# RWKV-7 and conformer layers on eight cores: buffers moved apart and together, and the data type of the doubling tile

## The chip, the cores and the metric

One Trainium2 chip, all 8 of its cores. Every core runs the same program on its own share of the batch: two prompt sequences of 256 tokens (group "P") and one sample sequence of 1024 tokens (group "S"). The cores don't exchange anything. The metric is the device time of the slowest core, in microseconds (us).

## The reference

Two layers, each with a residual branch: RMS norm with a modulation computed from a condition vector, a mixer, an output product, a second RMS norm and a gate. Layer 0's mixer is a bidirectional RWKV-7, layer 1's a conformer convolution (gated input product, depthwise convolution of width 31, layer norm, second gate). D is 1024, 16 heads of 64. What costs most is the recurrence of layer 0, in both directions, with a state S of 64 x 64 per head:

```
def _wkv7_step(S, inp):
    w, r, kk, k, b, v = inp
    sa = jnp.einsum('dbhij,dbhj->dbhi', S, -kk)
    S = S * w[..., None, :] + sa[..., :, None] * b[..., None, :] + v[..., :, None] * k[..., None, :]
    o = jnp.einsum('dbhij,dbhj->dbhi', S, r)
    return S, o
...
    s_fin, o = lax.scan(_wkv7_step, s0.astype(f32), seqs)
```

The inputs of the recurrence come from `xs = h + centred_shift_delta(h) * mu` (the mean of the two neighbouring tokens less the token itself, scaled by channel), multiplied by four weights w_in, and from two low-rank products (LoRA) for decay and in-context rate.

## The kernel before

The program is a list of operations, each with an engine and with the tiles that it reads and writes (`Prog.op`, line 79 on). The engines run their own operations in the order of the list; between engines, semaphores are set wherever a tile (or a numbered region of it) was last written or is still to be read by another engine. So two uses of one buffer wait for each other, whether the data has to do with each other or not. Nearly all matmuls and element-wise operations are recorded by two helpers, `mm` (line 617) and `X` (line 620), so the profile gives them these lines, and tiles tell them apart.

Group S goes through layer 0 and layer 1, then group P. In layer 0, `phase1` normalizes and transposes the tokens into h_fm, `lora_stage` computes the low-rank inputs lw_fm and la_fm, and then come eight chunks of 128 channels (two heads each). For each chunk `proj_stage` makes r, k, v and the gate: `project` (lines 508 to 545) multiplies h_fm by the weights wr and by wpall (the weights times mu/2, made on POOL), ScalarE copies the second product into Bpad, a buffer with a zero column around each sequence, and POOL forms the shifted difference in tmpd, in three operations, and adds it to the first product in a fourth. The weights of the next chunk are loaded and multiplied on POOL ahead of `wkv_chunk`.

`wkv_chunk` runs the recurrence over tiles of 128 tokens, forward (d = 0) and backward (d = 1): eight tiles in S, four in P. In each tile it needs the inverse of a 128 x 128 triangular matrix per head. It gets it by doubling: the tile YPT[0] or YPT[1] holds for each head a power Y, the partial inverse P and the transpose of Y, 384 columns; levels 0 to 6 (NLEV = 7) multiply them with one another on TensorE, ScalarE copies the result from its bank into the other YPT, and VectorE adds the old P. Level 0 has two products of 128 columns per head, levels 1 to 4 one of 128 and one of 256, level 5 two of 128, level 6 one of 128. Between the levels the first pieces of the next tile are placed: five transposes after level 0, the decay products with LwT (true fp32, against cm, mEx and mEd) after level 1, ten small products of QRP and BK after level 4. After level 6 the tail applies the inverse (Tinv, the last P, read by TensorE from YPT[1]) and updates the state ST; then come the masks that fill YPT[0] for the next tile (`pm`), on VectorE and POOL. In the backward direction VectorE also adds into o_acc in the tail, ahead of the masks.

Other buffers of the change: cf["ta"], cf["tb"] and cf["ksum"] are work tiles of 1024 columns, used by `phase1`, `sigmoid`, `wkv_chunk`, `phase3` and layer 1. In layer 1, zpad, the padded input of the convolution, is a view of YPT; mean and inverse deviation of the layer norm lie in Bpad and tmpd. Layer 1 also has matmuls of the fp32 matrix of ones with out_fm and ta.

Of the kernel before, what the change touches and what calls it, by code (L numbers as in the profile page):

```python
# [327 lines left out]
def build(stage="full", dbg_shape=None):  # L328
# [263 lines left out]
    BK_2 = [P.sb([128, 256], F32R, name="BK%d" % i) for i in range(2)]  # L592
    QRP_2 = [P.sb([128, 320], F32R, name="QRP%d" % i) for i in range(2)]
    Zt_2 = [P.sb([128, 2, 128], F32R, name="Zt%d" % i) for i in range(2)]
    AM_2 = [P.sb([128, 2, 448], F32R, name="AM%d" % i, nreg=2) for i in range(2)]
    Kd_2 = [P.sb([128, 128], F32R, name="Kd%d" % i) for i in range(2)]
# [2 lines left out]
    WU = P.sb([128, 2, 128], F32R, name="WU", nreg=2)
    QMs = P.sb([64, 2, 192], F32R, name="QMs", nreg=2)  # L600
    ST = [P.sb([64, 2, 64], F32R, name="ST%d" % d) for d in range(2)]
    identR = P.sb([128, 128], F32R, name="identR")
# [505 lines left out]
```

How the kernel before makes its waits and increments, by code:

```python
        def run(engobj, lst, is_sp=False):  # L180
            for o in lst:
                for (s, v) in o.waits:
                    engobj.wait_ge(s, v)
                ins = o.fn(engobj)
                if o.signal:
                    ins.then_inc(semof(o), 16 if o.isdma else 1)
            if is_sp:
                for (s, v) in finals:
                    engobj.wait_ge(s, v)
```

## Time and profile before

| | |
|---|---|
| median of 2 runs | 7669.43 us (7660.41 to 7678.45) |
| the profiled execution's own time | 7654.2 us |
| its span on the profiled core (core 5) | 7652.6 us |
| spans of the eight cores | 7640.7 to 7652.6 us |
| mean granted TensorE clock of the cores | 0.604 to 0.609 |
| instructions on TensorE | 17704 matmuls, 17704 weight loads |
| busy: TensorE, weight loads, VectorE, ScalarE, GpSimd | 64%, 49%, 37%, 29%, 14% |

The profile is of one execution, on the slowest core. PE is TensorE's matmuls, PEld its weight loads, DVE VectorE, ACT ScalarE, POOL GpSimd. The granted clock is given as a share of full speed, 2.4 GHz; its lower level is 0.50, 1.2 GHz. The program's names stand for tiles: bank<-YPT is a matmul that reads YPT on both sides. A matmul in fp32r is printed as f32 too, only writes of other engines show fp32r. "xg" also stands for the eight chunk tiles r, k, v and so on, which are views of xg.

### The profile page before, as it was taken

The page shows a single profiled execution, that of the slowest core. Times are in us where ns is not written, and L with a number is a line of the kernel's source. Part 1 is how long each engine was busy: PE and PEld are TensorE (multiplying, and loading weights), DVE is VectorE, ACT ScalarE, POOL GpSimd, SP SyncE. Part 2 cuts the span into 40 slices and gives each one's busy share as a digit, 9 for nine tenths or more (in the row PEclk, how much of TensorE's full clock was granted, in tenths as well). Part 3 has the DMA queues.
Part 4 walks back from the last instruction along what each step waited for, and adds up shares of the span by engine and source line. Part 5 has one row for each costly group of instructions (what it writes and reads, how often), then busy time and mean ns, then how long its engine had stood idle before and what let it go on. Part 6 is the DMA issues. An engine that isn't in the chain of part 4 may idle for free.

```text
span 7652.6 us, 77448 instructions; the slowest of 8 cores (7640.7 to 7652.6 us)
## 1 busy us (share of the span) xinstructions
PE 4883.9 (64%) x17704; PEld 3712.0 (49%) x17704; DVE 2816.5 (37%) x6730; ACT 2232.8 (29%) x6243; POOL 1107.3 (14%) x1346
## 2 busy tenths in 40 slices
PE   8477676665776657767676576337666665766653
PEld 8355455554554545545455353225444544544442
DVE  0233332433333333333333334623333433333345
ACT  0243232332333323323233201123332322333311
POOL 0400202102002020020200100030221122021010
PEclk9755656556555555565555687665555555555576
DMA  4100000000000000000000211120000000000131
GB/s 156 35 1 1 12 1 2 11 1 12 1 1 12 1 12 1 1 12 1 1 1 1 55 33 19 33 54 2 12 13 7 7 13 13 1 13 1 34 55 44
DMA packets 161618, 131.84 MB, mean 17 GB/s; under 512 B 16160, under 2 KB 139936, under 8 KB 161184
## 3 DMA queue, kind: packets, MB, share of 16 engines
q0 software_dynamic: 127104, 78.13, 5.1%
q1 hardware_dynamic: 34080, 48.76, 2.0%
q8 instruction: 170, 2.79, 0.1%
q14 instruction: 264, 2.16, 0.1%
HBM read 119.53 MB, written 7.34 MB: 17 GB/s over the span
## 4 chain that ended last, share of the span: by engine, by line
PE 49%; DVE 22%; ACT 10%; issue 10%; POOL 6%; DMA 1%; DVEq 1%; ACTq 1%; SPq 0%; POOLq 0%
PE bank L617 42%; DVE ta L620 6%; ACT YPT L620 4%; DVE YPT L620 4%; DVE xg L620 3%; POOL tmpd L539 3%; PE bank L620 3%; PE bank L415 2%; PE bank L522 2%; ACT tb L620 2%; DVE tb L620 1%; DVE ksum L620 1%; POOL tmpd L536 1%; POOL xg L543 1%; DVE ta L555 1%
## 5 line engine op out<-in xcount | busy, mean ns | idle before, releaser
L617 PE MATMUL bank<-YPT 128*128 128x128 f32 (+1 forms) x4992 | 1550.7, 432 | 805.9 <-DVE YPT L620 354.1
L617 PEld LDWEIGHTS bank<-YPT 128*128 128x128 f32 x4992 | 1165.7, 296 | 1097.2 <-issue 1035.1
L620 ACT CAST YPT<-bank 128x384 fp32r<-128x384 f32 (+2 forms) x2688 | 1056.9, 404 | 1252.5 <-PE bank L617 1061.4
L620 DVE TENSOR_TENSOR YPT<-YPT 128x128 fp32r<-128x128 f32 x1920 | 558.4, 292 | 1907.5 <-ACT YPT L620 1857.1
L620 POOL TENSOR_TENSOR YPT<-YPT,ident 128x128 fp32r<-128x128 f32 x384 | 173.9, 453 | 3141.2 <-DVE YPT L620 3091.1
L620 PE MATMUL bank<-ident,xg 128*128 128x128 f32 x960 | 271.0, 427 | 380.9 <-DVE xg L620 380.9
L617 PE MATMUL bank<-ta,ones_blk 128*128 128x512 f32 x96 | 91.2, 1089 | 503.8 <-DVE ta L620 503.8
L620 PEld LDWEIGHTS bank<-ident,xg 128*128 128x128 f32 x960 | 175.3, 214 | 457.7 <-issue 457.7
L617 PE MATMUL bank<-QRP,BK 64*128 64x128 f32 x1536 | 303.5, 423 | 61.3 <-DVE QRP L620 61.3
L617 PE MATMUL bank<-TM,AM 128*128 128x64 f32 x768 | 298.5, 396 | 47.9 <-DVE YPT L620 39.4
L617 PEld LDWEIGHTS bank<-QRP,BK 64*128 64x128 f32 x1536 | 268.3, 315 | 103.0 <-issue 99.5
L617 PE MATMUL bank<-h_fm,wr 128*128 128x512 f32 x576 | 176.1, 467 | 192.6 <-DVE ksum L620 192.6
L617 PE MATMUL bank<-YPT,wpall 128*128 128x512 f32 x744 | 212.6, 452 | 124.9 <-DVE YPT L620 124.9
L617 PE MATMUL bank<-ST,QMs 64*128 64x64 f32 (+1 forms) x768 | 275.6, 359 | 22.8 <-ACT ST L620 22.8
L617 PEld LDWEIGHTS bank<-ta,ones_blk 128*128 128x128 f32 x96 | 26.8, 319 | 529.3 <-issue 529.3
L617 PEld LDWEIGHTS bank<-TM,AM 128*128 128x128 f32 x768 | 238.3, 311 | 89.2 <-issue 80.0
L617 PE MATMUL bank<-WU,AM 128*128 128x64 f32 (+1 forms) x768 | 281.5, 367 | 0.0
L620 DVE TENSOR_TENSOR o_acc<-o_acc,bank 128x64 f32<-128x64 f32 x192 | 42.4, 221 | 634.9 <-PE bank L617 634.9
L539 POOL TENSOR_TENSOR tmpd<-tmpd,Bpad 128x1025 f32<-128x1025 f32 (+1 forms) x136 | 249.3, 1833 | 20.1 <-POOL tmpd L539 0.9
L617 PEld LDWEIGHTS bank<-YPT,wpall 128*128 128x128 f32 x744 | 163.4, 222 | 173.8 <-issue 131.3
L522 PE MATMUL bank<-h_fm,wpall 128*128 128x512 f32 x816 | 214.5, 407 | 48.5 <-ACT Bpad L532 48.4
L617 PEld LDWEIGHTS bank<-h_fm,wr 128*128 128x128 f32 x576 | 128.1, 227 | 238.1 <-issue 209.7
(177 smaller groups left out, 8094.2 us busy)
## 6 DMA issues: line engine op xcount, KB each, us to landing
wr<-w_in POOLq DMA_DIRECT2D x64, 512.0 KB, 4.8
xg<-ada_w SPq DMA_DIRECT2D x12, 2048.0 KB, 8.0
wr<-cv_w_in POOLq DMA_DIRECT2D x48, 512.0 KB, 5.0
xg<-xin SPq DMA_DIRECT2D x24, 512.0 KB, 5.4
h_fm<-w_out POOLq DMA_DIRECT2D x2, 4096.0 KB, 16.3
h_fm<-cv_w_out POOLq DMA_DIRECT2D x2, 4096.0 KB, 16.7
y_out<-xg SPq DMA_DIRECT2D x12, 512.0 KB, 2.6
wr<-w1cat POOLq DMA_DIRECT2D x2, 512.0 KB, 12.1
```

Of the source, the lines that this page charges most:

```text
L415: P.op("pe", (lambda s_, cb, b4, kc: lambda e: e.matmul(banks[0][:, cb * 2:(cb + 1) * 2], s_[:, kc, b4 * 128:(b4 + 1) * 128], scond[:, kc, :],
L522: P.op("pe", (lambda bk, w, kc, b: lambda e: e.matmul(bk[:, :], w[:, kc, :], h_fm[:, kc, b * 512:(b + 1) * 512], start=(kc == 0), stop=(kc ...
L536: P.op("pool", lambda e: e.tensor_tensor(tmpd[:, 1:W - 1], Bpad[:, 0:W - 2], Bpad[:, 2:W], ALU.add), reads=toks(Bpad), writes=toks(tmpd))
L539: P.op("pool", lambda e: e.tensor_tensor(tmpd[:, 1:W - 1], tmpd[:, 1:W - 1], Bpad[:, 1:W - 1], ALU.subtract), reads=toks(Bpad, tmpd), writ ...
L543: P.op("pool", (lambda pos, L, po: lambda e: e.tensor_tensor(out_t[:, pos:pos + L], out_t[:, pos:pos + L], tmpd[:, po:po + L], ALU.add))(p ...
L555: P.op("dve", lambda e: e.reciprocal(out_ap, tmp_t[:, 0:Tg]), reads=toks(tmp_t), writes=toks(wr))
L617: P.op("pe", lambda e: e.matmul(out_ap, lhsT, rhs, start=start, stop=stop), reads=toks(rd), writes=toks(wr))
L620: P.op(eng, lambda e: getattr(e, meth)(*args, **kw), reads=toks(rd), writes=toks(wr))
```

## The change

- Two data types are chosen by environment variables when the program is built: WDT (float32r, or float32 if WKV_F32 is 1) for the tiles TM, BK, QRP, Zt, AM, Kd, WU, QMs, ST, identR, and YDT (float32, or float32r if WKV_YR is 1) for YPT. With no variable set, WDT is float32r, as these tiles were, and YDT is float32, where YPT was float32r.
- The last level of the doubling writes its inverse into a new tile TinvR, which the tail reads in place of YPT[1].
- zpad of layer 1 becomes a tile of its own.
- Bpad and tmpd go: they become other names for cf["ta"] and cf["tb"], which grow by four columns. `proj_stage` now zeroes the pad columns first, as `lora_stage` did (`zero_pads`).
- The layer norm's statistics in layer 1 go to lw_fm and la_fm.

```
+WDT = F32 if _os.environ.get('WKV_F32') == '1' else F32R
+YDT = F32R if _os.environ.get('WKV_YR') == '1' else F32
...
-    Bpad = P.sb([128, TG + 4], name="Bpad")
-    tmpd = P.sb([128, TG + 4], name="tmpd")
...
     for nm in ("ksum", "ta", "tb"):
-        cf[nm] = P.sb([128, TG], name=nm)
+        cf[nm] = P.sb([128, TG + 4], name=nm)
+    Bpad, tmpd = cf["ta"], cf["tb"]
...
-    def lora_stage(g):
+    def zero_pads(g):
         off, lens, cond, Tg, nt, nblk = ginfo(g)
         offs_, width_ = seq_pad_offsets(lens)
         for si_, L_ in enumerate(lens):
             for col in (offs_[si_] - 1, offs_[si_] + L_):
                 X("pool", "memset", Bpad[:, col:col + 1], 0.0, wr=[Bpad])
+
+    def lora_stage(g):
+        off, lens, cond, Tg, nt, nblk = ginfo(g)
+        zero_pads(g)
         load_w(0, Dr["w1cat"], 4)
...
     def proj_stage(g, e_idx, prefetch_next=None):
         off, lens, cond, Tg, nt, nblk = ginfo(g)
+        zero_pads(g)
...
-    YPTall = P.sb([128, 2, 2, 384], F32R, name="YPT", nreg=4)
+    YPTall = P.sb([128, 2, 2, 384], YDT, name="YPT", nreg=4)
...
+    TinvR = P.sb([128, 2, 128], WDT, name="TinvR", nreg=2)
+    zpad_t = P.sb([128, 16 * (64 + CK - 1)], F32R, name="zpad")
...
-                        X("dve", "tensor_tensor", nxt[:, hh, 128:256], bk[:, 128:256], cur[:, hh, 128:256].bitcast(F32), ALU.add, rd=[bk] + ct, wr=nt_)
+                        X("dve", "tensor_tensor", TinvR[:, hh, :], bk[:, 128:256], cur[:, hh, 128:256].bitcast(F32), ALU.add, rd=[bk] + ct, wr=TinvR.r(hh))
...
-                    mm(bk[:, 64:192], Tinv[:, hh, 128:256], Zt[:, hh, :], [Tinv.toks[hh], Zt], bk)
+                    mm(bk[:, 64:192], TinvR[:, hh, :], Zt[:, hh, :], TinvR.r(hh) + [Zt], bk)
...
-        zpad_w = Vw(YPTall[:, :, :, :].rearrange("p a b c -> p (a b c)")[:, 0:nseg * segw], YPTall.toks)
+        zpad_w = Vw(zpad_t[:, 0:nseg * segw], zpad_t.toks)
...
-            X("act", "activation", Bpad[:, sl], banks[0][:, :], AF.Identity, scale=1.0 / D, rd=[banks[0]], wr=[Bpad])
+            X("act", "activation", lw_fm[:, sl], banks[0][:, :], AF.Identity, scale=1.0 / D, rd=[banks[0]], wr=[lw_fm])
...
-            X("act", "activation", tmpd[:, sl], tb[:, sl], AF.Exp, scale=-0.5, rd=[tb], wr=[tmpd])
+            X("act", "activation", la_fm[:, sl], tb[:, sl], AF.Exp, scale=-0.5, rd=[tb], wr=[la_fm])
```

## Rows read from the trace of the kernel before

**Rows 1.** The page: granted clock in 40 slices, and the chain's shares by line.
```profile
PEclk9755656556555555565555687665555555555576
...
PE bank L617 42%; DVE ta L620 6%; ACT YPT L620 4%; DVE YPT L620 4%; DVE xg L620 3%; POOL tmpd L539 3%; PE bank L620 3%; PE bank L415 2%; PE bank L522 2%; ACT tb L620 2%; DVE tb L620 1%; DVE ksum L620 1%; POOL tmpd L536 1%; POOL xg L543 1%; 
```

**Rows 2.** Groups of TensorE by shape (count | busy, mean of one | idle before).
```profile
L617 PE MATMUL bank<-YPT 128*128 128x128 f32 x3456 | 1225.3, 412 | 805.9 <-DVE YPT L620 354.1 <-ACT YPT L620 199.1 <-POOL YPT L620 147.2
L617 PE MATMUL bank<-YPT 128*128 128x256 f32 x1536 | 699.8, 475 | 0.0
...
L617 PE MATMUL bank<-LwT,m_lt 128*128 128x128 f32 x384 | 118.7, 412 | 0.0
```

**Rows 3.** Timeline of TensorE, one forward step (start, duration, what [idle before]).
```profile
1013.26 1.28 PE L617 MATMUL bank<-YPT 128*128 128x128 f32 x4
1014.34 1.29 PE L620 MATMUL bank<-ident,xg 128*128 128x128 f32 x5
1015.39 1.26 PE L617 MATMUL bank<-YPT 128*128 128x128 f32 x4
...
1022.09 1.25 PE L617 MATMUL bank<-YPT 128*128 128x128 f32 x4 [0.79 <-ACT YPT L620]
1023.27 0.47 PE L617 MATMUL bank<-QRP,BK 64*128 64x128 f32 x1
...
1024.80 1.11 PE L617 MATMUL bank<-YPT 128*128 128x128 f32 x4
...
1027.76 0.79 PE L617 MATMUL bank<-TM,AM 128*128 128x64 f32 x2 [0.22 <-DVE YPT L620]
...
1029.99 0.39 PE L617 MATMUL bank<-AM,WU 128*64 128x192 f32 x1 [0.29 <-ACT WU L620]
...
1034.40 1.23 PE L617 MATMUL bank<-YPT 128*128 128x128 f32 x3
```

**Rows 4.** Timeline of TensorE, backward: two starts of level 0, and a tail's start.
```profile
1183.17 0.66 PE L617 MATMUL bank<-YPT 128*128 128x128 f32 x2 [1.67 <-POOL YPT L620]
...
1221.99 0.82 PE L617 MATMUL bank<-TM,AM 128*128 128x64 f32 x2 [0.18 <-DVE YPT L620]
...
1230.68 0.66 PE L617 MATMUL bank<-YPT 128*128 128x128 f32 x2 [1.67 <-POOL YPT L620]
```

**Rows 5.** Timeline of all engines, one wide level.
```profile
1020.10 1.20 PE L617 MATMUL bank<-YPT 128*128 128x128 f32 x4 [0.79 <-ACT YPT L620]
...
1020.96 0.96 ACT L620 CAST YPT<-bank 128x384 fp32r<-128x384 f32 x2 [1.08 <-DVE BK L620]
1021.54 0.29 DVE L620 TENSOR_TENSOR YPT<-YPT 128x128 fp32r<-128x128 f32 x1
```

**Rows 6.** Timeline of TensorE: a step's start, and two levels at clock 1.00.
```profile
908.78 1.39 PE L617 MATMUL bank<-YPT 128*128 128x128 f32 x4
...
915.79 0.78 PE L617 MATMUL bank<-YPT 128*128 128x128 f32 x4 [1.11 <-DVE YPT L620]
917.50 1.12 PE L617 MATMUL bank<-YPT 128*128 128x128 f32 x4 [0.93 <-DVE YPT L620]
```

**Rows 7.** Windows in layer 1's sums: span, busy (count) by engine, granted clock, DMA.
```profile
4692.20:4695.60 3.40, 3.40 (x5) 1.35 (x4) 0.69 (x1) 1.87 (x3) 0.00 (x0) 0.50 0.00 0
4696.30:4701.00 4.70, 4.70 (x12) 2.09 (x11) 0.00 (x0) 0.00 (x0) 0.00 (x0) 1.00 0.01 3
4697.00:4712.00 15.00, 10.54 (x22) 3.39 (x20) 0.00 (x0) 3.15 (x5) 0.00 (x0) 1.00 0.00 0
```

**Rows 8.** Windows, core 5, a projection stage of group S.
```profile
2785.00:2815.00 30.00, 25.93 (x99) 21.20 (x97) 0.00 (x0) 7.05 (x13) 26.68 (x13) 0.81 0.00 1
```

**Rows 9.** Timeline around the projections of a first and of a later chunk.
```profile
303.79 1.88 POOL L536 TENSOR_TENSOR tmpd<-Bpad 128x1025 f32<-128x1025 f32 x1
...
1294.35 0.69 DVE L620 TENSOR_TENSOR out_fm<-ta,xg 128x512 fp32r<-128x512 f32 x1
...
1299.36 1.90 POOL L536 TENSOR_TENSOR tmpd<-Bpad 128x1025 f32<-128x1025 f32 x1 [41.16 <-ACT Bpad L532]
```

More of the change, by code:

```diff
@@ L23 @@
 DEC_C = float(np.exp(-0.5))
+import os as _os
+WDT = F32 if _os.environ.get('WKV_F32') == '1' else F32R
+YDT = F32R if _os.environ.get('WKV_YR') == '1' else F32
 class Tok:
@@ L454, in build @@
     for nm in ("ksum", "ta", "tb"):
-        cf[nm] = P.sb([128, TG], name=nm)
+        cf[nm] = P.sb([128, TG + 4], name=nm)
+    Bpad, tmpd = cf["ta"], cf["tb"]
+    P.op("pool", lambda e: e.memset(Bpad[:], 0.0), writes=toks(Bpad))
+    P.op("pool", lambda e: e.memset(tmpd[:], 0.0), writes=toks(tmpd))
     xn_buf = [cf["tb"], cf["ksum"]]
@@ L587, in build @@
     dcol = P.sb([128, 8], name="dcol")
-    TM_2 = [P.sb([128, 4, 128], F32R, name="TM%d" % i) for i in range(2)]
+    TM_2 = [P.sb([128, 4, 128], WDT, name="TM%d" % i) for i in range(2)]
     LwT = P.sb([128, 128], name="LwT")
@@ L591, in build @@
     ET = P.sb([128, 256], name="ET")
[L592 to L596, printed above, removed]
-    YPTall = P.sb([128, 2, 2, 384], F32R, name="YPT", nreg=4)
-    YPT = [Vw(YPTall[:, i], YPTall.toks[2 * i:2 * i + 2]) for i in range(2)]
[L599 to L602, printed above, removed]
+    BK_2 = [P.sb([128, 256], WDT, name="BK%d" % i) for i in range(2)]
+    QRP_2 = [P.sb([128, 320], WDT, name="QRP%d" % i) for i in range(2)]
+    Zt_2 = [P.sb([128, 2, 128], WDT, name="Zt%d" % i) for i in range(2)]
+    AM_2 = [P.sb([128, 2, 448], WDT, name="AM%d" % i, nreg=2) for i in range(2)]
+    Kd_2 = [P.sb([128, 128], WDT, name="Kd%d" % i) for i in range(2)]
+    YPTall = P.sb([128, 2, 2, 384], YDT, name="YPT", nreg=4)
+    YPT = [Vw(YPTall[:, i], YPTall.toks[2 * i:2 * i + 2]) for i in range(2)]
+    WU = P.sb([128, 2, 128], WDT, name="WU", nreg=2)
+    TinvR = P.sb([128, 2, 128], WDT, name="TinvR", nreg=2)
+    zpad_t = P.sb([128, 16 * (64 + CK - 1)], F32R, name="zpad")
+    QMs = P.sb([64, 2, 192], WDT, name="QMs", nreg=2)
+    ST = [P.sb([64, 2, 64], WDT, name="ST%d" % d) for d in range(2)]
+    identR = P.sb([128, 128], WDT, name="identR")
     P.op("dve", lambda e: e.tensor_copy(identR[:], C["ident"][:]), reads=toks(C["ident"]), writes=toks(identR))
@@ L899, in phase3 @@
                 X("dve", "scalar_tensor_tensor", tb[:, sl], bk[:, :], rs3[:, 0:1], ta[:, sl], ALU.mult, ALU.mult, rd=[bk, rs3, ta], wr=[tb])
-            X("pool", "tensor_tensor", xg[:, ti, :], xg[:, ti, :], tb[:, :], ALU.add, rd=xg.r(ti) + [tb], wr=xg.r(ti))
+            X("pool", "tensor_tensor", xg[:, ti, :], xg[:, ti, :], tb[:, 0:D], ALU.add, rd=xg.r(ti) + [tb], wr=xg.r(ti))
             if final:
@@ L987, in layer1 @@
                 mm(banks[1][:, :], ones[:, :], ta[:, hs], [ones, ta], banks[1], start=(kc == 0), stop=(kc == KC - 1))
-            X("act", "activation", Bpad[:, sl], banks[0][:, :], AF.Identity, scale=1.0 / D, rd=[banks[0]], wr=[Bpad])
-            X("dve", "tensor_tensor", tb[:, sl], Bpad[:, sl], Bpad[:, sl], ALU.mult, rd=[Bpad], wr=[tb])
+            X("act", "activation", lw_fm[:, sl], banks[0][:, :], AF.Identity, scale=1.0 / D, rd=[banks[0]], wr=[lw_fm])
+            X("dve", "tensor_tensor", tb[:, sl], lw_fm[:, sl], lw_fm[:, sl], ALU.mult, rd=[lw_fm], wr=[tb])
             X("dve", "scalar_tensor_tensor", tb[:, sl], banks[1][:, :], 1.0 / D, tb[:, sl], ALU.mult, ALU.subtract, rd=[banks[1], tb], wr=[tb])
             X("act", "activation", tb[:, sl], tb[:, sl], AF.Ln, bias=eps_cols["ln"][:], rd=[tb, eps_cols["ln"]], wr=[tb])
-            X("act", "activation", tmpd[:, sl], tb[:, sl], AF.Exp, scale=-0.5, rd=[tb], wr=[tmpd])
+            X("act", "activation", la_fm[:, sl], tb[:, sl], AF.Exp, scale=-0.5, rd=[tb], wr=[la_fm])
         load_w_plain(0, cw[:, 2 * D:2 * D + 128])
@@ L1005, in layer1 @@
                 X("dve", "tensor_tensor", ksum[:, sl], ksum[:, sl], bk[:, :], ALU.mult, rd=[ksum, bk], wr=[ksum])
-            X("dve", "tensor_tensor", ta[:, 0:Tg], zc[:, e_idx, 0:Tg], Bpad[:, 0:Tg], ALU.subtract, rd=out_fm.r(e_idx) + [Bpad], wr=[ta])
-            X("dve", "tensor_tensor", ta[:, 0:Tg], ta[:, 0:Tg], tmpd[:, 0:Tg], ALU.mult, rd=[ta, tmpd], wr=[ta])
+            X("dve", "tensor_tensor", ta[:, 0:Tg], zc[:, e_idx, 0:Tg], lw_fm[:, 0:Tg], ALU.subtract, rd=out_fm.r(e_idx) + [lw_fm], wr=[ta])
+            X("dve", "tensor_tensor", ta[:, 0:Tg], ta[:, 0:Tg], la_fm[:, 0:Tg], ALU.mult, rd=[ta, la_fm], wr=[ta])
             X("act", "activation", tb[:, 0:Tg], ta[:, 0:Tg], AF.Identity, bias=cvcols[:, e_idx, 2:3], scale=cvcols[:, e_idx, 1:2], rd=[ta, cvcols], wr=[tb])
```

7 lines of the change are left out of this document (2 added, 5 removed).

## The prediction

> **What bounds the kernel now.** I read the page first, then the groups of TensorE with their shapes kept apart, then the timeline of one tile. Of the chain that ended last 42% of the span is matmuls of line 617, and the clock line holds 5 or 6 tenths nearly everywhere: TensorE mostly runs at the lower of its two levels, 1.2 GHz [rows 1]. Those matmuls are mainly the doubling inside `wkv_chunk`: 3456 of 128 columns and 1536 of 256, 4992 in all [rows 2]. There are 12 tiles x 2 directions x 8 chunks = 192 tile steps, so 26 doubling matmuls in a step, 18 narrow and 8 wide. One forward step lasts 21.14 us, from 1013.26 to 1034.40 [rows 3]; six of them, from 908.78 [rows 6] to 1034.40, take 20.94 each. A backward one takes (1230.68 - 1183.17) / 2 = 23.76 us [rows 4]. 96 of each make 4.3 ms, over half the span, so the step decides.
>
> Within a step a wide level at the lower clock is a ring, not a queue: matmuls at 1020.10, the ScalarE copy at 1020.96, the VectorE add at 1021.54 [rows 5], the next level at 1022.09 [rows 3], so 1.99 us, of which TensorE is busy 1.20. The same level at the upper level of the clock took 917.50 - 915.79 = 1.71 us [rows 6].
>
> **What the change does to the matmuls.** With neither variable set, WDT is F32R as before, but YDT is F32: the tile YPT, both operands of all 4992, turns from fp32r into true fp32. The count shows what that is. `mEx` and `mEd` times LwT, true fp32, is asked for 192 times with m_lt and traced 384 times [rows 2], while YPT's 4992 equals what the program asks for: a true fp32 product is two LDWEIGHTS and two MATMULs, an fp32r product one of each. At the lower level, 0.50, four 512-column fp32 instructions start in 3.40 us, 0.85 each; at the upper, 1.00, eleven in 4.70 us, 0.427 each [rows 7]. Scaled by columns, and doubled for two instructions, a product costs:
> - 128 columns: 0.43 us at the lower level, 0.21 at the upper;
> - 256 columns: 0.85 and 0.43.
>
> Now four products (two narrow, two wide) take about 1.2 us at the lower level with their loads. After: 2 x 0.43 + 2 x 0.85 = 2.56 us lower, 1.28 upper. So everything hangs on the clock: fp32 at the lower level makes TensorE the bound of the doubling; at the upper it costs what the ring hides.
>
> **Which clock.** An unbroken run of fp32 products on 128 rows began at 0.50 and went on at 1.00, and the stretch after it, where TensorE waits between products, was at 1.00 throughout [rows 7]. A doubling level after the change is such an unbroken run when it starts low (2.56 of 2.7 us), and has waits once it is at the upper level. I take it that the clock rises in levels 0 and 1 of each step, holds through the levels, and falls in the tail (the block after the doubling, small fp32r matmuls, 1027.76 to 1034.40 [rows 3]), which stays as thin as now.
>
> **One forward step, level by level** (us; lower/upper). Level 0: four narrow products 1.71 and five transposes 1.05 [rows 3] give 2.78 (bound by TensorE); upper 2.05, bound by the ring of four ScalarE copies and POOL's, against 2.13 now (1013.26 to 1015.39). Level 1: 2.56 + three fp32 products with LwT (one of 256 columns, two of 128), 1.71, = 4.27; upper 2.15. Levels 2, 3: ring 1.99 plus what the wide product ends later, 0.7: 2.71; upper 1.71 + 0.3 = 2.0 (at either level the ring waits for the first head's pair, one narrow and one wide product, before ScalarE can copy its bank). Level 4: 2.56 + 1.53 (ten small ones, 1023.27 to 1024.80 [rows 3]) = 4.09; upper 1.28 + half of that, 2.15 with waits. Levels 5 and 6, narrow products only, take 2.96 together now (1024.80 to 1027.76 [rows 3]): an fp32 product ends some 0.2 us later at the lower level, once or twice in each ring, 3.34; upper 2.7. Doubling: 19.90 lower, 13.05 upper, 14.50 now. Tail: 6.64 now; upper 4.55, an estimate: the 4.4 us from 1029.99 are back-to-back small matmuls that about halve, the rest are ScalarE and VectorE waits. With level 0 lower, level 1 half and half (3.21), levels 2 to 6 upper (8.85) and the tail half and half (5.6): 20.45, against 20.94. That is -0.49 x 96 = -47 us.
>
> **Backward.** The tail takes 8.7 us, from 1221.99 to 1230.68 [rows 4]: it holds VectorE's adds into o_acc, then the masks and POOL's add, on which level 0 waits. They don't scale with the clock, and TensorE idles in level 0, so the clock rises later. Level 0 lower 3.45, level 1 three quarters lower 3.74, the rest 8.85, tail (8.7 + 6.8) / 2 = 7.75 (6.8: the 1.9 us between the last small matmul and level 0 stay, the rest shrinks as forward): 23.8, against 23.76: nothing.
>
> **The clock's third value.** In 2785 to 2815 core 5 was granted 0.81 in a dense stretch [rows 8]. All eight cores would now be dense at once far more often; at 0.81 the upper levels' matmuls end 0.15 to 0.2 us later each, 0.7 us in a step. I charge a quarter of the steps, 34 us (bounds: none, 0; all, 134). The Trainium skill, "TensorE: Matmul & The Clock Gate", Part 1, states a limiter at 13/16 once three cores of a die run dense matmuls. By that rule nearly all steps pay, and the sum is 100 us more; the trace agrees with the figure, 0.81.
>
> **Buffers.** Bpad and tmpd now are `ta` and `tb`. Between chunks the last reader of `ta` starts at 1294.35, takes 0.69, and POOL's first use of Bpad is at 1299.36, bound by the second half's matmuls [rows 9]: the wait, and two to four memsets of 0.1 us, lie behind those: 0. The projection is POOL's, in its order, and is unchanged. In the first chunk of each group the memsets of `zero_pads` queue on POOL behind the four weight products, so the first Bpad copy waits for them too, and POOL's add of 303.79 [rows 9] follows two copies and the memsets later: +2 us, twice, 4 us; if the LoRA's sigmoid, no longer beside POOL's work, surfaced too, 20. TinvR and zpad replace places in YPT that nobody else waited for: PE's order already puts the tail before the next level 0. Their copies have the same shapes: 0. LayerNorm's two statistics move to `lw_fm`, `la_fm`, idle there: 0.
>
> **Sum.** On the profiled execution's 7654.2: -47 + 0 + 34 + 4 = -9, 7645. The median of the two runs is 7669.4, 15 above: **7660 us**.
>
> **Rivals.**
> - *The clock stays low.* Forward 19.90 + 6.64 - 20.94 = +5.6, backward 20.57 + 8.7 - 23.76 = +5.5: (5.6 + 5.5) x 96 + 4 = 1070, and the 15: 8739 us, clearly slower. For it: today the whole stage is at 5 or 6 tenths [rows 1]. Against: [rows 7]. It decides once the lower level keeps hold beyond level 3 of each step. Chance 0.08.
> - *It rises late.* Level 1 wholly lower, and level 2: +1.06 + 0.71 = 1.77 a step, 192 steps: 340 more, 8000. Chance 0.18; the limiter's full price lies between.
> - *It hardly falls.* Level 1 upper (-1.06) and the tail upper (-1.05): -2.1 x 192 = -405: 7255. For it: the tail's small matmuls follow each other closely, and an upper stretch shortens the tail itself. Against: today the clock falls although the same tail comes round every 21 us. Chance 0.22. The bound, all upper: 17.6 and 20.3 a step, -653, 7020.
> - *The type costs nothing*, because a narrow fp32r product already costs as much: only the buffers, 7673. The wide ones and the count of LwT speak against. Chance 0.05.
>
> My own case has 0.47. A measurement here tells about 2% (153 us) from nothing. Faster by more than that: the clock that hardly falls, 0.22. Slower: low and late clock, 0.26. Within: 0.52. The range runs from most of the way to "hardly falls" to "rises late": 7340 to 8000; my own case alone spans 7520 to 7800 (the limiter's bounds and one level's worth of clock either way).
>
> **What would show it.** PE instructions up by 4992, PEld too, YPT counted 9984; granted clock in the stage clearly over today's 5 to 6 tenths; wide levels of about 2.0 us at 1.00; ScalarE and VectorE times unchanged; POOL's projection chain unchanged. I am wrong if the lower level holds in levels 2 to 4, if YPT is still 4992, or if the projection stage grows.

## The result, and the profile after

| | before | after |
|---|---|---|
| median | 7653.91 us (7648.12 to 7678.45) | 7868.54 us (7819.15 to 7973.15) |
| profiled execution, span of the slowest core | 7652.6 us | 7862.0 us |
| mean granted clock of the cores | 0.604 to 0.609 | 0.725 to 0.735 |
| TensorE matmuls | 17704 | 22696 |

The ratio is 1.0255, 95% interval 1.0231 to 1.028: slower by more than 2%. The time lies inside the stated range of 7340 to 8000 us, but the forecast itself, no measurable change (7660 us), was wrong. Each ratio in this document is taken over executions in which both dies ran undisturbed, so it can differ a little from the quotient of the medians shown.

The page of after, to be read against [rows 1]: PE's busy time and count, the granted clock in 40 slices, and the chain's shares by engine.

```profile
PE 5291.5 (67%) x22696; PEld 3983.8 (51%) x22696; DVE 2825.3 (36%) x6730; ACT 2245.5 (29%) x6243; POOL 1104.1 (14%) x1394
...
PEclk9777777777777777777777777667676666776776
...
PE 52%; DVE 22%; issue 9%; ACT 9%; POOL 6%; DVEq 1%; DMA 1%; ACTq 0%; SPq 0%; POOLq 0%
```

The clock line stands at 7 tenths where it stood at 5 and 6, and still the program is longer. VectorE, ScalarE and GpSimd are busy for 2825, 2246 and 1104 us, and were for 2817, 2233 and 1107. So the change is all in TensorE, and it consists of a higher clock and more instructions. The groups of TensorE by shape answer [rows 2] (mm is line 626 now, X line 629):

```profile
L626 PE MATMUL bank<-YPT 128*128 128x128 f32 x6912 | 1574.5, 344 | 577.9 <-DVE YPT L629 178.5 <-ACT YPT L629 177.4 <-POOL YPT L629 118.4
L626 PE MATMUL bank<-YPT 128*128 128x256 f32 x3072 | 1039.0, 424 | 0.0
```

Both counts have doubled: a doubling product is now two instructions, and 4992 more matmuls are all that was added. The timeline of TensorE for the start of one tail and the whole of the next forward step, core 6, answers [rows 3] (start, duration, what, [idle before]; level 0 starts at 1031.46):

```profile
1025.11 0.27 PE L626 MATMUL bank<-TM,AM 128*128 128x64 f32 x1 [0.17 <-DVE TinvR L629]
...
1031.46 2.08 PE L626 MATMUL bank<-YPT 128*128 128x128 f32 x8
1033.33 1.27 PE L629 MATMUL bank<-ident,xg 128*128 128x128 f32 x5
1034.40 2.77 PE L626 MATMUL bank<-YPT 128*128 128x128 f32 x8
...
1038.08 1.48 PE L626 MATMUL bank<-YPT 128*128 128x128 f32 x8
1040.16 1.58 PE L626 MATMUL bank<-YPT 128*128 128x128 f32 x8 [0.60 <-ACT YPT L629]
1042.22 1.69 PE L626 MATMUL bank<-YPT 128*128 128x128 f32 x8 [0.48 <-DVE YPT L629]
1044.71 1.22 PE L626 MATMUL bank<-YPT 128*128 128x128 f32 x8
1046.60 0.86 PE L626 MATMUL bank<-YPT 128*128 128x128 f32 x4 [0.67 <-ACT YPT L629]
1047.60 0.27 PE L626 MATMUL bank<-TM,AM 128*128 128x64 f32 x1
...
1053.41 2.07 PE L626 MATMUL bank<-YPT 128*128 128x128 f32 x8
```

And the windows of that step (span, busy (count) of PE, PEld, DVE, ACT, POOL, granted clock, DMA share, GB/s), for the tail, level 0, level 1 and level 2:

```profile
1025.11:1031.46 6.35, 5.28 (x20) 3.80 (x20) 2.51 (x9) 1.80 (x8) 0.91 (x2) 0.67 0.00 0
1031.46:1034.40 2.94, 2.94 (x15) 2.94 (x14) 0.00 (x0) 1.38 (x6) 0.29 (x1) 0.50 0.00 0
1034.40:1038.08 3.68, 3.68 (x15) 3.20 (x15) 0.41 (x2) 1.90 (x5) 0.30 (x1) 0.59 0.00 0
1038.08:1040.16 2.08, 1.48 (x11) 1.06 (x9) 0.47 (x2) 1.71 (x5) 0.00 (x0) 1.00 0.00 0
```

The clock falls within the tail (0.67 in the mean), stays at 0.50 through level 0, rises in level 1 and is at 1.00 from level 2 on. That is the course the prediction drew. What the levels cost at it is another matter: level 4 lasts from 1042.22 to 1044.71, 2.49 us at the upper clock, where before it lasted 2.71 at the lower one [rows 3]. Twice the clock buys back about what twice the instructions cost, and little more.

The same for all steps. These are means over the 80 forward and the 80 backward steps that have a next tile (192 tiles less the 32 that end a pass), from the starts of the levels in the trace, in us:

| forward | L0 | L1 | L2 | L3 | L4 | L5+L6 | tail | step |
|---|---|---|---|---|---|---|---|---|
| before | 2.28 | 2.75 | 1.96 | 1.84 | 2.55 | 2.91 | 6.69 | 20.97 |
| predicted | 2.78 | 3.21 | 2.0 | 2.0 | 2.15 | 2.70 | 5.60 | 20.45 |
| after | 3.03 | 2.98 | 2.12 | 2.19 | 2.50 | 2.97 | 6.31 | 22.08 |
| clock after | 0.50 | 0.76 | 0.96 | 0.96 | 0.96 | 0.96 | 0.69 | |
| clock before | 0.50 | 0.51 | 0.82 | 0.88 | 0.55 | 0.50 | 0.50 | |

| backward | L0 | L1 | L2 to L6 | tail | step |
|---|---|---|---|---|---|
| before | 2.80 | 2.84 | 9.47 | 8.74 | 23.83 |
| predicted | 3.45 | 3.74 | 8.85 | 7.75 | 23.8 |
| after | 3.47 | 2.87 | 9.62 | 8.29 | 24.24 |

The whole span cut up the same way (before, after): forward steps 1678 and 1766, backward steps 1907 and 1940, the doublings of the 32 last tiles 428 and 499, everything else (start, projections, group norm, layer 1, end) 3640 and 3657. Of the 209 us between the spans, 121 are in the steps, 71 in the last tiles, 17 elsewhere.

### The profile page after: what moved, and what is told of

It is laid out like the page before. It is cut to its first block, busy times and chain, and to the rows that moved or that the text cites. A ratio compares the mean times of both kernels' runs of the same rounds, so it can differ in the third digit from the quotient of the medians.

```text
span 7862.0 us, 87558 instructions; the slowest of 8 cores (7832.0 to 7862.0 us)
## 1 busy us (share of the span) xinstructions
PE 5291.5 (67%) x22696; PEld 3983.8 (51%) x22696; DVE 2825.3 (36%) x6730; ACT 2245.5 (29%) x6243; POOL 1104.1 (14%) x1394
## 4 chain that ended last, share of the span: by engine, by line
PE 52%; DVE 22%; issue 9%; ACT 9%; POOL 6%; DVEq 1%; DMA 1%; ACTq 0%; SPq 0%; POOLq 0%
PE bank L626 45%; DVE ta L629 6%; ACT YPT L629 3%; DVE xg L629 3%; POOL tb L541 3%; DVE YPT L629 3%; PE bank L629 3%; PE bank L524 2%; PE bank L418 2%; ACT tb L629 2%; DVE tb L629 1%; DVE ksum L629 1%; POOL tb L538 1%; POOL xg L545 1%; DVE ta L557 1%
## 5 line engine op out<-in xcount | busy, mean ns | idle before, releaser
L626 PE MATMUL bank<-YPT 128*128 128x128 f32 (+1 forms) x9984 | 2232.8, 369 | 577.9 <-DVE YPT L629 178.5
L626 PEld LDWEIGHTS bank<-YPT 128*128 128x128 f32 x9984 | 1643.2, 230 | 1022.8 <-issue 947.4
L629 ACT COPY YPT<-bank 128x384 f32<-128x384 f32 (+2 forms) x2688 | 1082.9, 403 | 1581.1 <-PE bank L626 1263.0
L629 DVE TENSOR_TENSOR YPT<-YPT 128x128 f32<-128x128 f32 x1920 | 560.4, 292 | 2136.3 <-ACT YPT L629 2121.5
L629 POOL TENSOR_TENSOR YPT<-YPT,ident 128x128 f32<-128x128 f32 x384 | 174.5, 455 | 3204.8 <-DVE YPT L629 3191.4
L626 PE MATMUL bank<-h_fm,wr 128*128 128x512 f32 x576 | 182.0, 479 | 192.2 <-DVE ksum L629 192.1
L626 PE MATMUL bank<-zpad,wpall 128*128 128x512 f32 x744 | 222.3, 469 | 122.5 <-DVE zpad L629 122.5
L626 PEld LDWEIGHTS bank<-zpad,wpall 128*128 128x128 f32 x744 | 173.9, 236 | 170.8 <-issue 129.3
L541 POOL TENSOR_TENSOR tb<-tb,ta 128x1025 f32<-128x1025 f32 (+1 forms) x136 | 249.2, 1832 | 20.1 <-POOL tb L541 0.4
L524 PE MATMUL bank<-h_fm,wr 128*128 128x512 f32 x816 | 224.3, 421 | 31.4 <-DMA wr<-w_in 30.2
L626 PE MATMUL bank<-QRP,BK 64*128 64x128 f32 x1536 | 203.9, 311 | 60.7 <-DVE QRP L629 60.7
```

The source lines that it names most:

```text
L524: P.op("pe", (lambda bk, w, kc, b: lambda e: e.matmul(bk[:, :], w[:, kc, :], h_fm[:, kc, b * 512:(b + 1) * 512], start=(kc == 0), stop=(kc ...
L541: P.op("pool", lambda e: e.tensor_tensor(tmpd[:, 1:W - 1], tmpd[:, 1:W - 1], Bpad[:, 1:W - 1], ALU.subtract), reads=toks(Bpad, tmpd), writ ...
L626: P.op("pe", lambda e: e.matmul(out_ap, lhsT, rhs, start=start, stop=stop), reads=toks(rd), writes=toks(wr))
L629: P.op(eng, lambda e: getattr(e, meth)(*args, **kw), reads=toks(rd), writes=toks(wr))
```

## Experiments

### Which half of the change: the type or the buffers

**e1_ypt_fp32r** is the kernel after with the type of YPT put back.

```
-YDT = F32R if _os.environ.get('WKV_YR') == '1' else F32
+YDT = F32R
```

> The changed kernel with YPT back in fp32r, so only the buffers are moved (YDT = F32R). Theory A, the type of YPT is the whole loss: the time of the kernel before plus 0 to 20 us, 7654 to 7674 us, 17704 matmuls, the projection stages as before. Theory B, the shared buffers (ta and tb as Bpad and tmpd, pad columns zeroed in every chunk) carry part of it: 7700 us or more, most of the 210 us if they carry it alone.

Measured: 7663.56 us beside 7664.01, ratio 0.9998 (0.9985 to 1.0011). Groups of TensorE:

```profile
L626 PE MATMUL bank<-YPT 128*128 128x128 f32 x3456 | 1213.5, 409 | 813.0 <-DVE YPT L629 386.8 <-ACT YPT L629 155.2 <-POOL YPT L629 141.5
L626 PE MATMUL bank<-YPT 128*128 128x256 f32 x1536 | 683.8, 465 | 0.0
```

The counts are those of [rows 2] again, busy time and the idle time before it are within 3%, and the parts of the span are back within 11 us (forward steps 1676, backward 1896, last doublings 429). All the moved and shared buffers, Bpad and tmpd on `ta` and `tb`, TinvR, zpad, the memsets, are worth nothing that can be measured.

**e2_only_type** is the reverse: the kernel before with its buffers. The tile YPT itself stays fp32r; only the 26 doubling products of a step read it as fp32, through a bitcast of both operands.

```
-                    Y, Pm, YT = cur[:, hh, 0:128], cur[:, hh, 128:256], cur[:, hh, 256:384]
+                    Y, Pm, YT = (cur[:, hh, c:c + 128].bitcast(F32) for c in (0, 128, 256))
...
-                        mm(bk[:, 0:256], YT, cur[:, hh, 0:256], ct, bk)
+                        mm(bk[:, 0:256], cur[:, hh, 256:384].bitcast(F32), cur[:, hh, 0:256].bitcast(F32), ct, bk)
```

> The kernel before, all buffers as they were, only the 26 doubling products of a step read YPT as fp32. Theory A: 7840 to 7880 us, 22696 matmuls, mean granted clock about 0.73. Theory B: under 7800 us. If A holds, e1's and e2's differences to before add up to that of the changed kernel within 20 us.

Measured: 7852.70 us, ratio 1.0246 (1.0221 to 1.0271), clock 0.724 to 0.742. That is the loss again, from the other side: in ratios e1 and e2 add up to 1.0244, beside 1.0255 (1.0231 to 1.028) for the change. The two together settle it: the type in which the products read YPT does it, the buffers don't.

### Which products: wide or narrow

**e6_wide**: the kernel before, only the 8 wide products of a tile in true fp32. **e7_narrow**: only the 18 narrow ones.

```
 e6:  mm(bk[:, 0:256], cur[:, hh, 256:384].bitcast(F32), cur[:, hh, 0:256].bitcast(F32), ct, bk)
 e7:  Y, Pm, YT = (cur[:, hh, c:c + 128].bitcast(F32) for c in (0, 128, 256))
      ... mm(bk[:, 0:256], cur[:, hh, 256:384], cur[:, hh, 0:256], ct, bk)
```

> The kernel before with only the 8 products of 256 columns of a step in true fp32 (levels 1 to 4), the 18 of 128 columns in fp32r. Theory C (the clock decides): these products make levels 1 to 4 dense enough for the clock to rise in level 1, as in the changed kernel; level 0 keeps its 2.1 us at 0.50 because its narrow products stay fp32r, the tail is that of the changed kernel: forward step 21.2 to 21.6 us, 7690 to 7760 us. Theory D (each fp32 product has its price, narrow and wide by columns: 8 x 256 against 18 x 128, nearly equal): half of the changed kernel's loss, 7740 to 7770 us.

> The kernel before with only the 18 products of 128 columns of a step in true fp32, the wide ones in fp32r. Theory C: level 0 grows by 0.8 us at 0.50, levels 1 to 4 are less dense than with wide fp32 products, the clock rises later in some steps: 7800 to 7950 us, as much as or more than with all products in fp32. Theory D: the other half of the loss, 7740 to 7770 us.

Measured: e6 7766.48 us, 1.0138 (1.01 to 1.0177); e7 7683.82 us, 1.0035 (1.0013 to 1.0057); before beside them 7670.45. Both bring the clock to 0.68 or 0.69 in the mean, and they don't add: 96 and 13 us alone, 189 together in e2. For e6 the forecast by price held (7740 to 7770); for e7 both forecasts, 7740 and more, were too high.

Where they lose is told by the same cut of the span. The steps of e7 take 1655 + 1860 us, 70 less than before: its forward step is 20.69 us against 20.97, its backward 23.26 against 23.83. The steps of e6 take 16 more. But the doublings of the 32 last tiles cost 70 us more in e7 and 65 in e6. One of them in e7, timeline of TensorE, levels 0, 1, 2 and 5 with the start of 6, then the window over it:

```profile
1033.13 2.07 PE L617 MATMUL bank<-YPT 128*128 128x128 f32 x8
1035.79 1.84 PE L617 MATMUL bank<-YPT 128*128 128x128 f32 x6 [0.58 <-ACT YPT L620]
1038.05 1.83 PE L617 MATMUL bank<-YPT 128*128 128x128 f32 x6 [0.42 <-DVE YPT L620]
...
1044.85 3.13 PE L617 MATMUL bank<-YPT 128*128 128x128 f32 x10 [0.46 <-DVE YPT L620]
...
1033.13:1048.68 15.55, 12.91 (x46) 10.31 (x45) 3.21 (x11) 5.96 (x16) 0.59 (x2) 0.50 0.01 2
```

The same stretch of e1, where everything is fp32r, window:

```profile
1037.81:1051.15 13.34, 9.18 (x27) 6.56 (x27) 3.13 (x11) 5.95 (x16) 0.58 (x2) 0.50 0.00 1
```

In a last tile no piece of a next one lies between the levels. In e7 TensorE waits after every level and the clock stays at 0.50 from end to end, in all 32 of them, so the extra instructions are paid at the lower clock and nothing comes back: 2.2 us a tile, 32 times.

The kernel after pays the same 2.2 us in another way. Window over one of its last doublings, core 6:

```profile
1053.41:1069.54 16.13, 13.07 (x53) 9.25 (x53) 3.12 (x11) 5.91 (x16) 0.59 (x2) 0.75 0.00 1
```

There the clock does rise, to 0.78 in the mean of the 32, and not one of them stays at 0.50. But levels 0 to 2 come before the rise or in it and take 2.6, 2.9 and 2.6 us where they took 2.1, 2.1 and 2.0, and levels 3 and 4, at 0.95 to 0.99, take 2.2, where the fp32r ones took 2.0 at 0.50: without other work between them they had little to win from the clock. So the last tiles cost 70 us in e7, 65 in e6 and 71 with both kinds together. The part of the loss that more than adds up lies in the steps: -70, +16, and +121 together.

**e13_narrow_not_last** tests the part of the last tiles in e7: it is e7 with the last tile of each pass left in fp32r.

```
 Y, Pm, YT = (cur[:, hh, c:c + 128].bitcast(F32) if nxt_pcs else cur[:, hh, c:c + 128] for c in (0, 128, 256))
```

> The kernel before, with the 18 narrow doubling products of a tile as true fp32, except in the last tile of each pass (no next tile to prepare), which stays fp32r: 160 tiles of 192. Theory: with all 192 tiles so, the steps that have a next tile were 28 us (forward) and 47 us (backward) shorter than before, and the 32 last doublings 70 us longer, because nothing lies beside them and they stay at clock 0.50. So without the last tiles the gain stays: the 75 us less some 20 elsewhere, 7600 to 7630 us beside 7665, ratio about 0.993, YPT counted 3456 - 576 + 2 x 2880 ... that is 6336 narrow products, and last doublings of 13.2 us again. Rival: a last tile leaves the clock or the masks in another condition for the stages behind it, or the steps' gain was an accident of one execution: ratio 1.000 to 1.0035 as with all tiles.

Measured: 7620.23 us beside 7666.84, ratio 0.9927 (0.9899 to 0.9955). The last doublings are back at 210 + 218 us, and the steps took 1646 + 1856 us on core 0 and 1669 + 1888 on the slowest, core 7. A kernel with 2880 true fp32 products, 5760 instructions, in the place of 2880 fp32r ones is faster than the one without them. As forecast (7600 to 7630); the idea that the last tiles carry e7's loss stands.

What a level costs at the upper clock, by the type of its products, are these medians over the levels of forward steps that lie wholly at 1.00 (us; the first column is from e10 below, whose doubling is all fp32r):

| | fp32r | narrow fp32 (e7) | wide fp32 (e6) | both (after) | the prediction |
|---|---|---|---|---|---|
| L2 | 1.79 | 1.86 | 2.03 | 2.05 | 2.0 |
| L3 | 1.78 | 1.85 | 2.05 | 2.16 | 2.0 |
| L4 | 1.83 | 1.87 | 2.16 | 2.35 | 2.15 |
| L5 | 1.62 | 1.86 | 1.62 | 1.89 | 2.70 for L5 and L6 |
| L6 | 0.91 | 1.07 | 0.91 | 1.07 | |
| sum | 7.93 | 8.51 | 8.77 | 9.52 | 8.85 |

The five levels took 9.26 us before, mostly at the lower clock. Narrow fp32 adds 0.58 to 7.93 and wide 0.84, together 1.59: nearly a sum. The gain of the clock, 9.26 less 7.93 = 1.33, is there once. Either kind alone is paid by it, 0.75 and 0.49 us to the good; both together are not, 0.26 to the bad. That is why the steps of e6 and e7 don't add up to those of after.

### Can the clock be held through the tail

**e4_fill_tail** is the kernel after with six fp32r products of 512 columns in the gaps of the tail, into a bank that nobody reads.

```
 mm(banks[5][:, :], identR[:, :], h_fm[:, 0, 0:512], [identR] + h_fm.r(0), banks[5])
```

> The changed kernel with six more fp32r products of 512 columns in each step's tail, written to bank 5, where nothing reads them (2 after the first pair, 1 after the second, 1 after the third, 1 per head at the end); everything else is computed as before. Theory C, what is lost comes from the clock that falls in the tail and stays at 0.50 through level 0 and half of level 1: in spite of 1.3 us more work a step at the upper level the clock holds, levels 0 and 1 go from 2.95 and 2.98 us to 2.1 and 2.2, and the time falls to 7350 to 7600 us. Theory D, the fp32 products cost it at either level (TensorE-bound levels): the clock may hold, but the time is that of the changed kernel or up to 250 us more (6 x 0.21 us x 192).

Measured: 7956.88 us, ratio 1.0357 (1.0311 to 1.0403), worse than after; the forecast of 7350 to 7600 failed. Windows of core 4 over a tail, a level 0 and a level 1 in which it worked:

```profile
1031.83:1037.46 5.63, 5.37 (x26) 3.78 (x27) 2.59 (x9) 1.92 (x10) 0.92 (x2) 1.00 0.01 1
1037.46:1039.46 2.00, 1.60 (x14) 1.39 (x13) 0.00 (x0) 1.26 (x7) 0.29 (x1) 1.00 0.00 0
1039.46:1041.72 2.26, 2.26 (x14) 2.10 (x15) 0.33 (x2) 1.66 (x5) 0.30 (x1) 1.00 0.00 0
```

Held so, tail, level 0 and level 1 take 9.89 us; in after they take 12.3 in the mean. But it held in few steps: 14 of the 80 forward tails lie wholly at 1.00, the mean clock in them is 0.72 (0.69 without the filling), their mean length 7.25 us against 6.31. The 14 take 5.7 us, and the 14 whose mean clock is under 0.6 take 8.1: where the clock falls all the same, the fillers run at the lower one and stand in the way of the small matmuls.

**e8_fill_dense** fills the tail more densely, with true fp32 products, and places one before level 0 in the backward direction.

```
 mm(banks[5][:, 0:256], ident[:, :], C["cmF"][:, 0:256], [ident, C["cmF"]], banks[5])
```

> The changed kernel with true fp32 products of 256 columns in the tail, nobody reads them (one after each of the first three groups, one per head at the end; backward one more ahead of level 0): as much TensorE time as in the run with six fp32r ones, 2.1 us a step at the upper level, but with the passes closer together. Theory C: where the earlier fill let the clock fall in most tails, it now holds in most: levels 0 and 1 at 2.0 and 2.25 us, tail 5.7 to 6.3, forward step 19.6 to 20.5 us, 7450 to 7650 us. Theory D: the added work is simply added, 7900 to 8250 us.

Measured: ratio 1.0174 (1.0154 to 1.0195), a little better than after's 1.0255, but from two executions only (7792.39 and 7806.57 us); the forecast of 7450 to 7650 failed. On core 0 of the profiled execution, whose span is 7704.5 us, the forward tails' mean clock is 0.92 and the forward step 21.44 us, the backward 23.36. So the clock can be held in most tails (63 of 80 forward). Level 0, whose median was 2.93 us in after, takes 2.05 where it lies wholly at 1.00, and 2.11 in the median of all. But the tail itself takes 6.27 us even at 1.00: the fillers have eaten what the clock gives.

**e9_before_fill** does the same to the kernel before (all fp32r), with fillers behind the products of levels 0 and 2 to 6 as well (in units of 128 columns, by level).

```
+            LF = (2, 0, 2, 2, 1, 2, 1)
...
+                fill(LF[lev])
```

> The kernel before, fp32r throughout, with the same fill in the tail and one fp32 product of 128 or 256 columns after each level but level 1, into the time in which TensorE waits for the ring. Theory C: clock at 1.00 in most of the stage, levels at 1.75 to 2.1 us, step 17.8 to 19.5 us forward, 7000 to 7350 us, under both kernels. Theory D: 2 to 4 us more a step, 8000 us or more.

Measured: 7599.08 us beside 7670.45, ratio 0.99 (0.9865 to 0.9935), at a clock of 0.74 to 0.75; the forecast was 7000 to 7350. Its forward tails take 5.90 us at 1.00 (39 of 80), and 9.54 where they lie wholly at 0.50 (13).

**e10_fill_levels** keeps the fillers of the levels alone: one true fp32 product of 256 columns behind the products of levels 2, 3 and 5, one of 128 behind those of 4 and 6, none in levels 0 and 1, none in the tail.

```
+            LF = (0, 0, 2, 2, 1, 2, 1)
...
+                fill(LF[lev], 0 if lev < 4 else 5)
                 for hh in range(2):
```

> The kernel before, fp32r throughout, with one fp32 product that nobody reads after levels 2, 3, 5 (256 columns) and 4, 6 (128 columns), none in the tail and in levels 0 and 1. Theory C: what the lower clock costs lies in the levels, where the time freed by the upper level is the ring's, and the fill sits in TensorE's waits: levels 2 to 6 at 1.00 take 1.8, 1.8, 1.85, 1.6, 0.95 us (8.0 against 9.2 to 9.4 of before), tail and level 0 as before: -1.2 to -1.8 us in a step, 7300 to 7450 us. If the fill's own time counts (theory D), 0.3 us each and more: 7750 us or more.

Measured: 7432.84 us (7417.95 to 7449.82) beside 7669.64, ratio 0.9692 (0.9661 to 0.9723). The timeline of TensorE, core 2, levels 2 to 6 of a forward step, and windows over levels 3 to 6 and over the tail:

```profile
970.03 1.20 PE L617 MATMUL bank<-YPT 128*128 128x128 f32 x4
971.03 0.86 PE L617 MATMUL bank<-cmF,ident 128*128 128x256 f32 x2
972.03 0.95 PE L617 MATMUL bank<-YPT 128*128 128x128 f32 x4
...
973.90 0.76 PE L617 MATMUL bank<-YPT 128*128 128x128 f32 x4 [0.50 <-DVE YPT L620]
...
975.68 0.86 PE L617 MATMUL bank<-YPT 128*128 128x128 f32 x4
976.38 0.65 PE L617 MATMUL bank<-cmF,ident 128*128 128x256 f32 x2
977.30 0.66 PE L617 MATMUL bank<-YPT 128*128 128x128 f32 x2 [0.28 <-ACT YPT L620]
...
972.03:978.21 6.18, 5.32 (x33) 3.86 (x33) 4.07 (x17) 2.51 (x6) 0.00 (x0) 1.00 0.00 1
978.21:984.70 6.49, 5.73 (x21) 4.17 (x20) 2.37 (x9) 1.84 (x8) 0.91 (x2) 0.51 0.00 0
```

The fillers lie where TensorE waits for ScalarE's copy anyway, so they cost next to nothing: level 3 at 1.00 takes 1.78 us in the median of the forward steps, and took as much before, where it happened to lie at 1.00. Level 4 takes 1.78 us here (973.90 to 975.68) where it took 2.71 [rows 3]. Levels 0 and 1 are as before (2.29 and 2.78), levels 4 to 6 take 4.39 instead of 5.46, and the tail 6.33 instead of 6.69, at a mean clock of 0.62 instead of 0.50 (in the one shown it is 0.51). The steps are 19.59 and 22.04 us, 255 us less in all; the last tiles 11 more. This is the fastest kind of kernel found here, 5.5% below after by the medians.

The Trainium skill, "TensorE: Matmul & The Clock Gate", Terms, prices a lowered clock as the time spent at it, times one less the share of the clock. By the records of the granted clock, core 5 of before spent 6049 us at 0.50 and core 2 of e10 4783, so that rule gives 633 us; the measured spans differ by 236. The trace disagrees with it here. A level of before that lies wholly at 0.50 takes 2.0 us (level 3) and one at 1.00 takes 1.8, not half: the rest of it is the copy on ScalarE and the add on VectorE.

**e12_fill_gaps** is e10 with two more fillers of 128 columns in the first gaps of the tail.

> The level fill of the other run and two fp32 products of 128 columns in the tail, where TensorE waits for ScalarE's two copies. Theory C: they fit the waits (0.5 and 0.3 us at either level, price 0.43 at 0.50 and 0.21 at 1.00), so the tail is as long as without them and the clock falls later in some steps: 0 to 60 us less than the run without them. If they surface at 0.50: 20 to 50 us more.

Measured: 7420.57 us (7417.39 to 7423.12), ratio 0.9676 (0.9649 to 0.9703); its interval overlaps that of e10, and its steps are the same within 0.05 us (19.64 and 22.09). Two fillers in the tail neither hold the clock there (0.61 in the mean of the forward ones, 0.62 in e10) nor hurt. The forecast, 0 to 60 us less than e10, leaves nothing to tell apart: 12 us less is measured.

### What lifts the clock

**e11_narrow_1to6** is e7 with level 0 left in fp32r.

> The kernel before with the 14 products of 128 columns of levels 1 to 6 in true fp32, level 0 and the wide ones in fp32r. Against the run with all 18 narrow ones: level 0 back at 2.1 and 2.8 us from 3.0 and 3.45 (theory C: it runs at 0.50 in any case, so each fp32 product there costs its lower price), levels 1 to 6 unchanged or level 1 +0.3 us, since the clock rises a little later: 7540 to 7620 us, faster than before by 1%. If the upper clock needs a dense level 0, levels 1 and 2 stay at 0.50 and it is 7700 us.

Measured: 7783.74 us beside 7669.64, ratio 1.0149 (1.0124 to 1.0173): slower than e7, by taking fp32 out. The forecast of a gain failed, and the rival, that the rise needs a dense level 0, came nearer but was too low too. Timeline, core 7, levels 2 to 6 and the start of the tail, and two windows:

```profile
1011.64 0.92 PE L617 MATMUL bank<-YPT 128*128 128x128 f32 x6
...
1015.25 1.62 PE L617 MATMUL bank<-YPT 128*128 128x128 f32 x6 [0.86 <-DVE YPT L620]
1018.34 2.07 PE L617 MATMUL bank<-YPT 128*128 128x128 f32 x8
1020.79 1.57 PE L617 MATMUL bank<-YPT 128*128 128x128 f32 x4 [0.38 <-DVE YPT L620]
1022.17 0.39 PE L617 MATMUL bank<-TM,AM 128*128 128x64 f32 x1
...
1011.64:1018.34 6.70, 5.00 (x30) 4.32 (x29) 3.45 (x14) 3.25 (x8) 0.00 (x0) 0.75 0.00 0
1018.34:1023.00 4.66, 3.91 (x15) 3.19 (x14) 1.37 (x5) 0.96 (x3) 0.00 (x0) 0.50 0.02 5
```

Here the clock rises at level 2 and is gone again in level 4, so that levels 5 and 6 pay their fp32 at the lower level: 2.45 us for level 5 (1018.34 to 1020.79), against 1.86 at 1.00. In the mean of the forward steps the clock is 0.56, 0.91, 0.99, 0.85, 0.78, 0.78 in levels 1 to 6, where e7 has 0.72, 0.98, 0.98, 0.97, 0.88, 0.87. So without the dense products of level 0 the clock rises later, and it also falls earlier. Why the clock falls in level 4 in some steps and not in others, with the same work in them, was not settled.

**e3_all_fp32** sets the other variable's type too, so that the tail's tiles are fp32 as well.

```
-WDT = F32 if _os.environ.get('WKV_F32') == '1' else F32R
+WDT = F32
```

> The changed kernel with WKV_F32's choice too: all matmuls of wkv_chunk in true fp32, 10 to 20 small ones after level 4, 24 to 48 in the tail. Theory C: the tail's TensorE work doubles but it is denser, so the clock falls later or not at all; per step +1.5 to +2.5 us in the tail, -0.5 to -1.5 in levels 0 and 1, 7900 to 8250 us. Theory D (cost by instruction, clock as in the changed kernel): tail 6.3 to 9.5 us, 8450 us or more.

Measured: 8987.37 us, ratio 1.171 (1.1673 to 1.1746), clock 0.702 to 0.708. The forward step is 27.44 us, 5.4 more than after, 4.2 of them in the tail (10.5 against 6.31; 7.3 in the 12 of 80 that lay wholly at 1.00) and 1.3 in level 4, where the ten small products double. That is the forecast by price (8450 or more). There is twice the work in the tail, yet the clock in it is no higher than in after (0.63 and 0.69 in the mean).

## Why the prediction was right and wrong

- **The instructions**: right. Two per product, 9984, PE up by 4992.
- **The buffers cost nothing, or 4 us**: right; e1 measures 0.9998 with an interval of 0.13% to either side.
- **The course of the clock** (lower in level 0, rising in level 1, upper from level 2, falling in the tail): right. Level 1 was taken as half and half; its mean clock is 0.76, and it came out 0.23 us cheaper forward and 0.87 backward. The clock does not stay low, and doesn't hold through the tail, so those two rivals are out. Nor does it rise late: the time came out between the forecast and that rival's 8000, but with level 1 at 0.76 and level 2 at 0.96 in the mean, not by its mechanism.
- **The tail, 5.6 us**: the second largest miss. "Upper 4.55, half and half 5.6" measured 6.31, and 8.29 backward against 7.75. Two errors in it. The estimate of 4.55 was too low: the tail from 1047.60 to 1053.41 in after takes 5.81 at a mean clock of 0.80, and a line through after's 80 forward tails, length against mean clock, ends at 5.2 for 1.00 (an estimate: none of them lies there; those held at 1.00 by fillers in e4 take 5.7, fillers included). And the clock falls early in the tail (a mean of 0.69, where half and half of the time would be 0.75). 0.71 us forward, 0.54 backward, 100 us over 160 steps.
- **Levels 2 to 6, 8.85 us at the upper clock**: the term that decided, and the largest miss. It measured 9.52 at 1.00, and 9.78 in the mean forward. The prediction let the ring wait for the first head's pair alone, and let the rest be hidden. The traces show the second head's pair on the ring too, even at the upper clock. In level 2, forward and wholly at 1.00, ScalarE's first copy starts 0.91 us after the level in after and 0.64 in e10 (all fp32r); then the second copy waits for the second head's products in 61 of 64 levels of after, 0.18 us in the median, and in none of 22 of e10. With 8.85 these levels would have been 0.4 below before's 9.26; they are 0.5 above, forward. 0.93 us forward, 0.77 backward, 136 us over 160 steps.
- **Level 0**: 2.78 predicted, 3.03 forward; 3.45 and 3.47 backward. 22 us.
- **Level 1** gives back 0.23 and 0.87: -88 us. These four make 0.25 - 0.23 + 0.93 + 0.71 = 1.66 us forward, 0.02 - 0.87 + 0.77 + 0.54 = 0.46 backward, 170 us over 160 steps (1.63 and 0.44 by the steps' own means). That level 1 gave back a third of what the other three cost was luck, not a term that was right.
- **96 steps of one kind**: wrong in kind. Sixteen tiles in each direction have no next tile. The sum booked them as any other, -0.5 us forward, none backward; they cost 2.2 us more each, 71 us. e13 shows it from the other side: leave the last tiles out and a loss of 0.35% becomes a gain of 0.7%. The trace of before had the sign of it: its steps reach the upper clock in levels 2 to 4, while its last tiles lie at 0.50 throughout.
- **The limiter, 34 us**: about right. By the records of the granted clock the cores of die 1 spent 624 to 692 us at 0.81, those of die 0 304 to 457, and their spans are 7850.2 to 7862.0 and 7832.0 to 7841.0 us (before, no core spent more than 99 us there). Some 18 us for some 275 us more of it; an estimate from that quotient is 45 us for core 6. The Trainium skill, "TensorE: Matmul & The Clock Gate", Part 1, lets a die fall to 13/16 when three of its cores run dense matmuls; the value is in this trace, but level 2 lay wholly at 1.00 in 64 of the 80 forward steps of core 6 and in 76 of the 80 backward, so the clock of this load was not held down by it.

So the step of the prediction that failed is its price list at the upper clock: levels 2 to 6 at 8.85 us, which took 9.52, and the tail at 5.6, which took 6.31; beside it stands the count of 96 equal steps, with the last tiles left out. The mechanism it described, a doubled count against a doubled clock, is what the traces show. "Within 2%" came out of a difference of two large terms, a doubled count and a doubled clock, each mis-sized by some tenths of a us a step. In sum: the 160 steps were put at -36 us (80 times -0.49 and +0.04) and came to +121; the last tiles at -8 and came to +71; the rest at +4 and came to +17; the limiter's 34, booked apart, are inside the measured steps. 157 + 79 + 13 - 34 = 215, of the 218 us between -9 and +209.

## What to carry to other kernels

A busier engine at a higher clock is not a faster kernel: an fp32 level at the upper clock took as long as the fp32r level at the lower (medians of 1.89 beside 1.86 us for level 5, 1.07 beside 1.06 for level 6). If the clock is what is wanted, place products that nobody reads where TensorE waits in any case, and nowhere else: in the levels they gave 3.1%; with more of them in level 0, in the tail and before the backward level 0 (e9) two thirds of that were gone again, and no run separates these three. And count the iterations at the ends of a loop apart: what hides a cost, or lets the clock pay for it, in the middle of a pass is missing in its last tile.

## What the runs showed that was not expected

- Extra work made the kernel faster in two ways: 3.1% with fillers in the levels (e10; 3.2% in e12, 1.0% in e9), 0.7% with true fp32 in the narrow products of all but the last tiles (e13).
- Taking fp32 out of level 0 alone made e7 slower, 1.0149 beside 1.0035: the clock rose later and fell earlier. Why it fell earlier is open.
- A last tile of after costs 2.2 us more at a mean clock of 0.78, the same as one of e7 at 0.50.
- The kernel before had part of the upper clock already, 0.82 and 0.88 in levels 2 and 3 of its forward steps, hidden in a page that says 5 and 6 tenths.
